# Decoder trunk on eight cores: 16 of 22 row tiles of both down projections with the tokens stationary

## The edit

Of each down projection the first 16 row tiles (8 pairs) are computed another way: `h` of 64 tokens is stationary and the weights move, 512 columns at a time. The two row tiles of a pair go to the two column halves of the array, and their sums lie in PSUM partitions 0 to 63 and 64 to 127 of banks 6 and 7. In the first layer the four halo tokens that are still needed are computed the same way in column quarters (bank 5). The pairs are placed between the blocks of their layer: one behind each of the blocks 3 to 8 and two behind block 9, and the weight stream is ordered to suit. ScalarE and VectorE copy the sums to SBUF, and after the last block `added` transposes them, adding the two halves, into the banks of the down projection, whose six other row tiles follow as before.

```diff
+SIDE_PAIRS = FFN_BLOCKS - 3
+SIDED = (0, 1)
+def feed_forward(l):
+    up, down = FIRST[f"up{l}"], FIRST[f"down{l}"]
+    order, pairs = [], SIDE_PAIRS if l in SIDED else 0
+    for b in range(FFN_BLOCKS):
+        order += range(up + ROW_CHUNKS * b, up + ROW_CHUNKS * (b + 1))
+        for p in side_after(b, pairs):
+            order += (down + 2 * p, down + 2 * p + 1)
+    return order + list(range(down + 2 * pairs, down + FC))
+def side_after(b, pairs=SIDE_PAIRS):
+    return [p for p in range(pairs) if min(p + 3, FFN_BLOCKS - 2) == b]
...
-ORDER = [c for c in range(CHUNKS) if PLAN[c] != "x"]
+ORDER = [c for c in LOADS if PLAN[c] != "x"]
...
+        SUMS, SUMS_HALO = 6, 5
+        sums_sb, sums_halo_sb, pair = xt[:, 0:2, :], xt[:, 2, :], xt[:, 3, 0:HALF]
...
             def ffn(g0):            # ScalarE
...
+                    if g == g0 + FFN_BLOCKS - 2 and g0 in SIDE_DONE:
+                        act.wait_ge(chunk_done, SIDE_DONE[g0])
+                        act.activation(sums_sb[:, 0, :], ps[:, SUMS, :], ACT.Copy).then_inc(sums_act, 1)
...
             def ffn(g0):            # VectorE
...
+                    if g == g0 + FFN_BLOCKS - 2 and g0 in SIDE_DONE:
+                        dve.wait_ge(chunk_done, SIDE_DONE[g0])
+                        made = dve.tensor_copy(sums_sb[:, 1, :], ps[:, SUMS + 1, :])
+                        if SIDE_HALO[g0]:
+                            made = dve.tensor_copy(sums_halo_sb, ps[:, SUMS_HALO, :])
+                        made.then_inc(sums_dve, 1)
...
+            dve.tensor_tensor(pair, ident[:, 0:HALF], ident[:, HALF:P], ALU.add).then_inc(pair_ready, 1)
...
             def project(n, order, ready):
...
+                begin = 2 * SIDE_PAIRS if n % 2 and n // 2 in SIDED else 0
...
-                for i in range(last - 1 if n < 3 else last):
+                for i in range(begin, last - 1 if n < 3 else last):
...
+            def side(g0, p):
+                c0 = FIRST["down0" if g0 == UP0 else "down1"]
+                pe.wait_ge(h_ready, FEED[g0 + p] + 1)
+                for k in (2 * p, 2 * p + 1):
+                    wait_chunk(c0 + k)
+                first, last = p == 0, p == SIDE_PAIRS - 1
+                for j in range(2):
+                    for e in range(2):
+                        k = 2 * p + e
+                        made = pe.matmul(ps[e * HALF:(e + 1) * HALF, SUMS + j, :], h[:, k, HALO:T],
+                                         raw[:, SLOT[c0 + k], j * BLOCK:(j + 1) * BLOCK], start=first, stop=last)
+                if SIDE_HALO[g0]:
+                    for e in range(2):
+                        for j in range(2):
+                            k, at = 2 * p + e, HALF * e + QUARTER * j
+                            made = pe.matmul(ps[at:at + QUARTER, SUMS_HALO, :], h[:, k, NORM_FROM[1]:NORM_FROM[1] + QUARTER],
+                                             raw[:, SLOT[c0 + k], j * BLOCK:(j + 1) * BLOCK], start=first, stop=last)
+                made.then_inc(chunk_done, 2)
+            def added(n, g0):
+                at, sided = NORM_FROM[n], [l for l in SIDED if l <= n // 2]
+                pe.wait_ge(pair_ready, 1)
+                pe.wait_ge(sums_act, len(sided))
+                pe.wait_ge(sums_dve, len(sided))
+                for j in range(2):
+                    for m in range(4):
+                        for half in (0, HALF):
+                            feats = slice(m * P + half, m * P + half + HALF)
+                            pe.matmul(ps[half:half + HALF, ZB + j, m * T + HALO:(m + 1) * T], sums_sb[:, j, feats], pair,
+                                      start=m == 0, stop=False)
+                            if SIDE_HALO[g0]:
+                                pe.matmul(ps[half:half + HALF, ZB + j, m * T + at:m * T + HALO], sums_halo_sb[:, feats],
+                                          pair[:, QUARTER * j:QUARTER * j + HALO - at], start=False, stop=False)
...
                     rows(BLOCK_CHUNK[g], dst, TZ, lambda k: x[:, k, at:T])
+                    if g0 in SIDE_DONE:
+                        for p in side_after(g - g0):
+                            side(g0, p)
+                        if g == g1 - 1:
+                            added(n + 1, g0)
```

More of the change, by code:

```diff
@@ L13 @@
 HALF = 64
+QUARTER = 32
 CORES = 8
@@ L59 @@
 FREE = FIRST["up0"] + 16
+SIDE_PAIRS = FFN_BLOCKS - 3
[10 more added lines that the diff above has]
+    return [p for p in range(pairs) if min(p + 3, FFN_BLOCKS - 2) == b]
+LOADS = [c for s in dict.fromkeys(s for s in PLAN if s not in "xk") if s[:4] != "down"
+         for c in (feed_forward(int(s[2])) if s[:2] == "up" else range(FIRST[s], FIRST[s] + PLAN.count(s)))]
+LOADS = list(range(FIRST["q"])) + LOADS
+ISSUE = {c: i for i, c in enumerate(LOADS)}
 WIDTH = [PIECES[c // 2] * ATT if s in "xk" else WIDE for c, s in enumerate(PLAN)]
 OFFSET = [P * sum(WIDTH[:c]) for c in range(CHUNKS)]
-ORDER = [c for c in range(CHUNKS) if PLAN[c] != "x"]
+ORDER = [c for c in LOADS if PLAN[c] != "x"]
 SLOT = {c: i % RING for i, c in enumerate(ORDER)}
@@ L193, in trunk_program @@
         h_ready = sem("h_ready")
+        pair_ready = sem("pair_ready")
+        sums_act = sem("sums_act")
+        sums_dve = sem("sums_dve")
         def col(c):
@@ L219, in trunk_program @@
         NORM_FROM = (0, 2, 4, HALO)
+        SIDE_DONE = {g0: DONE[FIRST[f"down{l}"] + 2 * SIDE_PAIRS - 1] for l, g0 in enumerate((UP0, UP1)) if l in SIDED}
+        SIDE_HALO = {g0: NORM_FROM[1] < HALO and g0 == UP0 for g0 in (UP0, UP1)}
         def banked(g):
@@ L232, in load @@
                 src = stream[OFFSET[c]:OFFSET[c] + P * WIDTH[c]].rearrange("(p n) -> p n", p=P)
-                if c >= FREE:
-                    was = c - FLIGHT
+                if ISSUE[c] >= FREE:
+                    was = LOADS[ISSUE[c] - FLIGHT]
                     if PLAN[was] == "x":
@@ L256, in _ @@
             sp.dma_start(table[:, :], table_in).then_inc(table_loaded, 16)
-            for c in range(FIRST["v"], CHUNKS):
+            for c in LOADS[FIRST["v"]:]:
                 load(c)
@@ L713, in project @@
                 at, c0, last = NORM_FROM[n], FIRST[PROJ[n]], len(order) - 1
+                begin = 2 * SIDE_PAIRS if n % 2 and n // 2 in SIDED else 0
                 def half(i, j):
-                    return tiles(ps[:, ZB + j, at:4 * T], T, c0 + i, j * BLOCK, h[:, order[i], at:T], i == 0, i == last)
-                for i in range(last - 1 if n < 3 else last):
+                    return tiles(ps[:, ZB + j, at:4 * T], T, c0 + i, j * BLOCK, h[:, order[i], at:T],
+                                 begin == 0 and i == 0, i == last)
+                for i in range(begin, last - 1 if n < 3 else last):
                     wait_chunk(c0 + i)
```

## What the kernel has to compute

```
def conv_glu_ffn(x, w_up, conv_w, conv_b, w_down):
    gu = causal_dwconv(x @ w_up, conv_w, conv_b)
    g, u = jnp.split(gu, 2, axis=-1)
    return (jax.nn.silu(g) * u) @ w_down

for l in range(DEPTH):
    ...                                    # m: attention and pooling (l = 0), short convolution (l = 1)
    x = layer_norm(DN_ALPHA * x + m, mix_ln_g[l], mix_ln_b[l])
    f = conv_glu_ffn(x, ffn_w_up[l], ffn_conv_w[l], ffn_conv_b[l], ffn_w_down[l])
    x = layer_norm(DN_ALPHA * x + f, ffn_ln_g[l], ffn_ln_b[l])
```

## The kernel as it stood

| | |
|---|---|
| time, median of 3 runs | 368.75 us (364.4 to 369.19) |
| the profiled execution's own time | 368.15 us |
| its span, core 2 (cores 357.9 to 366.4) | 366.4 us |
| PE busy, records | 292.8 us (80%), 6160 |
| PE weight loads, records | 243.9 us (67%), 6160 |
| DVE, ACT busy | 107.7 us (29%), 59.4 us (16%) |
| chain that ended last: PE, "issue", all else | 60%, 35%, 5% |
| weights moved, mean rate | 102.67 MB, 280 GB/s |
| packets of the instruction queue | 48, 0.79 MB |
| mean granted TensorE clock, core 2 | 0.895 |

### Profiler output for the unedited kernel

One profiled execution on the slowest core, in us unless ns is written; L12 is line 12 of the kernel. 1 busy time (PEld: TensorE's weight loads), 2 busy tenths in 40 slices (PEclk: granted clock), 3 DMA queues, 4 the chain that ended last, 5 costly groups with the idle time before them and its releaser, 6 DMA issues.

```text
span 366.4 us, 13417 instructions; the slowest of 8 cores (357.9 to 366.4 us)
## 1 busy us (share of the span) xinstructions
PE 292.8 (80%) x6160; PEld 243.9 (67%) x6160; DVE 107.7 (29%) x399; ACT 59.4 (16%) x169; POOL 3.6 (1%) x15
## 2 busy tenths in 40 slices
PE   4999999999679959476766869875879866779991
PEld 1444674445679859465766868765769856779991
DVE  0030173441012853423300013730104664244003
ACT  1000113232000162213100000120000332213001
POOL 1000000000000000000000000000000000000000
PEclk9989898989985898999889889999955898999996
DMA  7999999999996799999999999999998999960001
GB/s 213 308 330 336 340 306 350 328 320 315 236 330 221 249 303 323 326 334 325 311 313 331 333 317 305 317 328 314 342 331 274 294 317 331 351 268 6 4 4 29
DMA packets 29624, 102.67 MB, mean 280 GB/s; under 512 B 4352, under 2 KB 4480, under 8 KB 29568
## 3 DMA queue, kind: packets, MB, share of 16 engines
q1 hardware_dynamic: 29568, 101.82, 85.7%
HBM read 101.55 MB, written 0.26 MB: 278 GB/s over the span
## 4 chain that ended last, share of the span: by engine, by line
PE 60%; issue 35%; DVE 1%; DMA 1%; ACT 0%; POOLq 0%; POOL 0%; SPq 0%; ACTq 0%
PE ps L603 37%; PE ps L625 9%; PE ps L671 8%; PE ps L738 1%; PE ps L645 1%; PE ps L739 1%; DMA raw<-stream 1%; PE ps L656 1%; PE ps L707 1%; PE ps L748 0%; ACT x L379 0%; PE ps L749 0%; DVE pt L479 0%; DVE kt L474 0%; PE ps L690 0%
## 5 line engine op out<-in xcount | busy, mean ns | idle before, releaser
L603 PE MATMUL ps<-x,raw 128*64 128x66 f32 (+2 forms) x2816 | 93.9, 230 | 34.8 <-issue 34.8
L603 PEld LDWEIGHTS ps<-x,raw 128*64 128x64 f32 x2816 | 90.9, 143 | 37.6 <-issue 37.6
L603 PE MATMUL ps<-h,raw 128*64 128x68 f32 (+3 forms) x1920 | 63.5, 229 | 18.0 <-issue 18.0
L603 PEld LDWEIGHTS ps<-h,raw 128*64 128x64 f32 x1920 | 61.6, 143 | 19.6 <-issue 19.4
L603 PE MATMUL ps<-pt,raw 128*64 128x72 f32 (+2 forms) x768 | 37.8, 277 | 5.8 <-issue 5.4
L603 PEld LDWEIGHTS ps<-pt,raw 128*64 128x64 f32 x768 | 35.6, 185 | 6.9 <-issue 6.5
L625 PE MATMUL ps<-xt,raw 128*128 128x512 f32 x64 | 34.3, 707 | 5.3 <-DMA raw<-stream 5.3
L344 ACT ACTIVATE v<-ps,table 128x68 f32<-128x68 f32 (+1 forms) x72 | 23.4, 405 | 64.5 <-PE ps L603 58.3
L545 DVE SCALAR_TENSOR_TENSOR v<-ps,table,v 128x68 f32<-128x68 f32 (+1 forms) x72 | 15.6, 280 | 57.4 <-ACT v L344 57.4
L671 PE MATMUL ps<-raw,xt 128*128 128x512 f32 x64 | 31.0, 642 | 0.0
L625 PEld LDWEIGHTS ps<-xt,raw 128*128 128x128 f32 x64 | 14.3, 226 | 24.3 <-issue 24.3
(11 more groups left out here) (86 smaller groups left out, 141.1 us busy)
## 6 DMA issues: line engine op xcount, KB each, us to landing
raw<-stream SPq DMA_DIRECT2D x187, 512.0 KB, 6.6
xt<-stream SPq DMA_DIRECT2D x3, 512.0 KB, 9.2
xt<-stream SPq DMA_DIRECT2D x2, 256.0 KB, 4.0
raw<-stream SPq DMA_DIRECT2D x2, 256.0 KB, 4.8
own<-own_in SPq DMA_DIRECT2D x1, 344.0 KB, 12.2
wpool<-wpool_in SPq DMA_DIRECT2D x1, 256.0 KB, 17.7
out<-x SPq DMA_DIRECT2D x2, 128.0 KB, 2.1
table<-table_in SPq DMA_DIRECT2D x1, 228.0 KB, 17.2
```

The source lines that it names most:

```text
L603: made = pe.matmul(dst[half:half + HALF, j * step:j * step + n], raw[:, SLOT[c], at + j * P + half:at + j * P + half + HALF], moving, star ...
```

## Expected

It took the kernel to be bound by DMA engines nearly full until 327 us and by TensorE stopping after every 128 matmul records. Gains of 14 us and 9 us, less 3 us, made about 348 us, range 337 to 360.

## Measured

The kernel now needs 5.8% less time.

| | before | changed |
|---|---|---|
| time, median of 4 runs | 368.38 us (364.4 to 369.19) | 346.69 us (345.36 to 351.14) |
| ratio, 95% interval | | 0.9419 (0.9325 to 0.9514) |
| the profiled execution's own time | 368.15 us | 345.36 us |
| its span | 366.4 us (core 2) | 343.5 us (core 0) |
| packets of the instruction queue | 48 | 42 |

The kernel became 5.8% faster, 21.7 us between the medians; 348 us had been forecast.

What follows compares the result with a forecast made beforehand.

Steps and rivals of the forecast that it cites:

- The gaps are instruction fetches behind the weight traffic: TensorE, after every 128 matmul records: waits of 1.8 to 3.2 us, read as instruction fetches, summing to 58.2 us.
- Column parts with different moving rows overlap: Changed down projections: column halves with different moving data run together, so a pair of row tiles needs 1.8 us as before.
- Wide records fill the gaps: Layer 0, 11 blocks at 6.0 us: wide records fill their gaps and add some 8 us beyond.
- Layer 0 gives 14 us, layer 1 gives 9 us: Sum for each layer with the change: layer 0 takes 85 us for 99, layer 1 takes 70 us for 79.
- 3 us off for a lower clock and for waits on data: Taken off the gain as TensorE nears the stream: 3 us for a lower granted clock and waits on data.
- The total: Whole kernel: 348 us, range 337 to 360; chance of being faster by over 2% 0.84.

## Review

### Why the prediction was right, and where its steps missed

The main cause of the 21.7 us: while the weights stream in, TensorE stops after every 128 narrow matmul records for about 1.8 us, 58.2 us in all, because its next instructions, fetched by DMA beside the weight traffic, arrive late. The change put long records into the time of those stops and needed 736 records fewer, so the stops fell to 34.3 us, and when the stream ended, at about 328 us in both kernels, TensorE had 128 records left and not 950. The work behind the stream is what set the end, and it alone became shorter: 38 us from the last weights to the last instruction before, about 16 after.

Point by point:

- *The gaps are instruction fetches behind the weight traffic.* Right, and both halves are shown. The traffic: with the same instructions and half the weight traffic the stops shrank from 33 of 1.76 us to 28 of 0.98 us, and the kernel took 309.4 us where 370.9 us were measured beside it. Not all of those 61.5 us are the stops: between the two profiles TensorE's matmul busy time fell too, from 292.8 to 265.2 us, at a mean granted clock of 0.975 where it had been 0.895. The fetch: each of the 27 stops of more than 1 us before ended 1.2 to 1.6 us after a packet of the instruction queue had landed, and the counts agree, with 48 instruction packets for 12,320 TensorE records (matmuls and weight loads), 42 for 10,848, and stops every 128 matmuls with their 128 weight loads. By the Trainium skill's page "Runtime: NRT & Kernel Launch", section "Instruction fetch mechanics", an engine's instructions come in blocks of 16 KiB, 256 instructions; the trace agrees, with 0.79 MB in 48 packets and 128 matmuls plus 128 loads in a run. The same page of the Trainium skill takes the fetch to be mostly hidden; in this kernel it is not while weights flow (58.2 us of stops), and the measurement decides.
- *Column parts with different moving rows overlap.* Right. The eight wide records of a pair on column halves took 1.72 us, where 1.8 us had been forecast, and on quarters eight took 1.00 us, together 8 us for the first layer where 7 us had been forecast. The Trainium skill's page "TensorE: Matmul & The Clock Gate", section "Part 3: Packing small matmuls", has matmuls on different tiles of the array run concurrently; this trace agrees, with eight records in 1.00 us.
- *Wide records fill the gaps.* Right, and the deciding point. The new order with narrow records was worth 0.8 us; the new form, run in a row behind the blocks, 5.9 us; both together 21.7 us (the first two on one chip, the last on another). With half the traffic the whole change was worth nothing that could be measured (312.1 against 309.4 us, within the spread).
- *Layer 0 gives 14 us, layer 1 gives 9 us.* The sum was right, the split was not. In the two profiles the feed-forward part of layer 0, from the last matmul of the norm before it to its last row tile, went from 99.4 us (116.96 to 216.40) to 81.8 us (105.37 to 187.14): 17.7 us less, where 14 had been forecast. That of layer 1, from the last steps of the norm before it to its last row tile, went from 79.8 us (275.29 to 355.13) to 81.3 us (250.13 to 331.45): no less at all, where the forecast had 70 us. The step that failed is the one that took each stage by itself: it let layer 1 start 14 us earlier and still charged it only its own work. But the stream ends when it ended before. What layer 0 gains moves records of layer 1 out of the quick stretch behind the stream (341 records in 10 us) into the time of the stops (195 to 251). Changed alone, the layers were worth 8.1 and 10.0 us by the medians.
- *3 us off for a lower clock and for waits on data.* This term was not borne out. The mean granted clock of the slowest core was higher in the profile after (0.933, before 0.895), and there TensorE waited 0.8 us for weights once the first projection had begun. The stop of 2.2 us in the last row tiles, at 325 us, ended 1.5 us after an instruction packet had landed. What did come is that TensorE keeps near the stream: on the slowest core no load waited for a ring slot, where 55 us of such waits stood before.
- *The total.* 348 us was forecast and 346.7 measured, partly because errors cancelled: between the two profiled spans (22.9 us) layer 0 gave 17.7 us, everything behind it together took 6.4 us more, and 11.6 us had been gained before the first changed layer began. This early lead is not the change's doing: the first projection's 64 records took 34.3 us in the profile of before, at a granted clock down to 0.81, and 30.1 us in the one after, at 1.00. But it does not make the gain either. The variant with the new order and all the old records reached the first layer as early (its 1,061st matmul record at 110 us in both, median of the cores) and spanned 363.2 us, median of the cores, where the changed kernel spanned 342.8 us, though on another chip.

### What to carry to other kernels

When TensorE idles in short regular stops while it waits for nothing, count its records between them before looking for a missing semaphore: stops every 128 matmuls that shrink with the DMA traffic, and that end a fixed time after an instruction packet lands, call for fewer and longer instructions, placed so that a long one runs where a stop would be. Fewer instructions in a bunch elsewhere leave the stops where they are. And where a stream of weights sets the pace, price a saving by the work that is left behind the stream's end, not stage by stage.

### What the runs showed of the hardware

- While weights flowed at about 320 GB/s, each of TensorE's 27 stops of more than 1 us ended 1.2 to 1.6 us after a 16 KiB packet of the instruction queue had landed; such a packet came every 256 TensorE records.
- Eight records of 512 float32 columns on four column quarters, with four different pieces of moving rows, took 1.00 us, on two halves 1.72 us, where a record of 512 columns on the full width took 0.40 us (25 in 10 us at a granted clock of 1.00): 3.2 and 1.9 times the rate.
- The end of the weight stream hardly moves with what TensorE does: the last weights landed at 317 to 332 us on every core in all six kernels with the full traffic, although on the slowest core loads waited 55 us for ring slots in the kernel before and not once in the changed one.
- With half the weight traffic the cores' mean granted TensorE clock was 0.962 to 0.988; with the whole traffic and the same records, in the variant with the new order only, 0.917 to 0.940. One profile each; what ties the two was not tried.
